# One layer of a hybrid decoder: each 1 MB weight tile loaded as two halves of its columns

**Profiler page.** The page is one execution under the profiler, slowest core; times in us unless marked ns, Lnnn a source line. Parts: engine busy times, 40 slices in busy tenths (PEclk is TensorE's granted clock), DMA queues, the critical chain, the costliest instruction groups (busy, mean ns, idle before and its releaser), DMA issues.

```text
span 386.4 us, 4769 instructions; the slowest of 8 cores (380.6 to 386.4 us)
## 1 busy us (share of the span) xinstructions
PE 365.6 (95%) x1706; PEld 250.9 (65%) x1706; DVE 305.6 (79%) x447; ACT 245.2 (63%) x318; POOL 45.2 (12%) x78
## 2 busy tenths in 40 slices
PE   7999999999999999999999989977999999989994
PEld 4988686867778888768668667633665655545331
DVE  0665987769897805898888988999999999999721
ACT  3465653778775508778777949764567897867311
POOL 1010002040505000501404103110000000000000
PEclk9999999999999999999999999996999999999998
DMA  7993385423536110539259566868499999998961
GB/s 214 322 361 123 123 298 180 165 122 109 219 109 220 60 48 19 215 109 345 91 217 329 173 198 255 327 204 346 142 322 345 349 365 348 354 330 301 303 262 27
DMA packets 13382, 86.46 MB, mean 224 GB/s; under 512 B 1496, under 2 KB 2152, under 8 KB 3375
## 3 DMA queue, kind: packets, MB, share of 16 engines
q1 hardware_dynamic: 12649, 85.63, 63.2%
q10 hardware_dynamic: 710, 0.53, 0.5%
HBM read 85.36 MB, written 0.26 MB: 222 GB/s over the span
## 4 chain that ended last, share of the span: by engine, by line
DVE 48%; PE 37%; issue 7%; ACT 7%; ACTq 1%; POOL 0%; DVEq 0%; POOLq 0%
DVE w_lo L881 24%; PE bank L1318 6%; PE bank L1578 5%; PE bank L1313 5%; PE bank L1314 5%; DVE xc L1016 3%; DVE u_c L1237 3%; ACT w_hi L553 3%; PE bank L1388 3%; PE bank L1392 3%; PE bank L1389 3%; PE bank L1296 3%; DVE l L1040 2%; DVE f_t L996 1%; DVE pq L996 1%
## 5 line engine op out<-in xcount | busy, mean ns | idle before, releaser
L881 DVE TENSOR_TENSOR w_lo<-w_raw,w_hi 128x2048 fp32r<-128x2048 f32 x66 | 149.1, 2282 | 12.6 <-ACT w_hi L553 12.5
L553 ACT ACTIVATE w_hi<-w_raw 128x2048 fp32r<-128x2048 f32 x63 | 118.8, 1908 | 1.3 <-PE bank L1318 1.2
L1313 PE MATMUL bank<-w_hi,h_hi 128*66 128x512 f32 (+1 forms) x144 | 57.8, 401 | 0.0
L1314 PE MATMUL bank<-w_hi,h_lo 128*66 128x512 f32 (+1 forms) x144 | 56.6, 393 | 0.0
L1388 PE MATMUL bank<-h_hi,w_hi 128*128 128x512 f32 x128 | 51.4, 401 | 0.0
L1389 PE MATMUL bank<-h_lo,w_hi 128*128 128x512 f32 x128 | 50.4, 394 | 0.0
L1318 PE MATMUL bank<-w_lo,h_hi 128*66 128x512 f32 (+1 forms) x144 | 39.4, 395 | 1.8 <-DVE w_lo L881 1.8
L1313 PE MATMUL bank<-w_hi,g_hi 128*66 128x512 f32 x88 | 34.8, 396 | 0.3 <-issue 0.3
L1314 PE MATMUL bank<-w_hi,g_lo 128*66 128x512 f32 x88 | 34.6, 393 | 0.0
L1392 PE MATMUL bank<-h_hi,w_lo 128*128 128x512 f32 x128 | 32.4, 395 | 0.0
L1318 PEld LDWEIGHTS bank<-w_lo,h_hi 128*66 128x66 f32 (+1 forms) x144 | 22.6, 159 | 13.4 <-DVE w_lo L881 3.8
(11 more groups left out here) (190 smaller groups left out, 552.7 us busy)
## 6 DMA issues: line engine op xcount, KB each, us to landing
w_raw<-weights_dram SPq DMA_DIRECT2D x77, 1024.0 KB, 7.1
x_in<-x_dram SPq DMA_DIRECT2D x4, 512.0 KB, 11.3
lru_w<-lru_w_dram SPq DMA_DIRECT2D x1, 1024.0 KB, 19.5
v_own<-v_tm ACTq DMA_DIRECT2D x2, 132.0 KB
x<-x_dram SPq DMA_DIRECT2D x1, 264.0 KB
g_post<-gains_dram SPq DMA_DIRECT2D x1, 264.0 KB
g_pref<-gains_dram SPq DMA_DIRECT2D x1, 264.0 KB
valid<-there_dram SPq DMA_DIRECT2D x1, 256.0 KB, 19.5
```

The costliest lines, as they stand in the source:

```text
L553: A(w_hi[PART_SLOT[n]][:, :], w_raw[RAW_SLOT[n]][:, :], ACT.Copy).then_inc(hi_ready, 1)
L881: V.tensor_tensor(w_lo[PART_SLOT[n]][:, :], w_raw[RAW_SLOT[n]][:, :], w_hi[PART_SLOT[n]][:, :].bitcast(F32), ALU.subtract).then_inc(lo_rea ...
L1313: MM(psum, xh, part_of(w_hi, n, k), start=first, stop=False)
L1314: return MM(psum, xl, part_of(w_hi, n, k), start=False, stop=False)
```

**Starting point.**

| what | value |
|---|---|
| median of 3 runs | 387.36 us (387.16 to 388.36) |
| the profiled execution | 388.14 us; span of its slowest core 386.4 us |
| spans of the 8 cores | 380.6 to 386.4 us, granted TensorE clock 0.984 to 0.990 |
| busy: TensorE, VectorE, ScalarE | 95%, 79%, 63% |
| DMA | 86.46 MB in 13382 packets, mean 224 GB/s |
| weight tiles | 77 transfers of 1024 KB, median 7.1 us from issue to landing |

**Computes.**

```python
h = rmsnorm(x, norm_pre_mix)                       # x: 512 x 1024, f32
xa, ga, q, fz, vi, og, gate_a, gate_b = split(h @ w_in)     # w_in: 1024 x 8192
ya = rg_lru(causal_dwconv(xa)) * gelu(ga)          # per-block gates, a scan over tokens
yb = norm(hgrn2(q, fz, vi)) * silu(og)             # chunked linear attention
mix = sigmoid(gate_a) * (ya @ w_branch_a) + sigmoid(gate_b) * (yb @ w_branch_b)
x = x + rmsnorm(mix @ w_out, norm_post_mix)
u_gate, u_val = split(causal_dwconv(rmsnorm(x) @ w_up))     # w_up: 1024 x 5632
x = x + rmsnorm((gelu(u_gate) * u_val) @ w_down, norm_post_ffn)   # w_down: 2816 x 1024
```

**Change tried.** Each tile is fetched by two transfers of 128 x 1024 f32 (512 KB, 4 KB in each partition), first the left columns, then the right ones. Both go to the same buffer, on the same queue, and count on the same semaphore, so every reader now waits for 32 increments for each tile instead of 16. The wait ahead of a tile's issue stays as it was and stands before the first half alone.

```diff
-                sp.dma_start(w_raw[RAW_SLOT[n]][:, :], wts[n]).then_inc(w_landed[RAW_SLOT[n]], 16)
+                for c in range(2):
+                    half = slice(WT // 2 * c, WT // 2 * c + WT // 2)
+                    sp.dma_start(w_raw[RAW_SLOT[n]][:, half], wts[n, :, half]).then_inc(w_landed[RAW_SLOT[n]], 16)
...
-                act.wait_ge(w_landed[RAW_SLOT[n]], 16 * RAW_SLOT[:n + 1].count(RAW_SLOT[n]))
+                act.wait_ge(w_landed[RAW_SLOT[n]], 32 * RAW_SLOT[:n + 1].count(RAW_SLOT[n]))
...
-                dve.wait_ge(w_landed[RAW_SLOT[n]], 16 * RAW_SLOT[:n + 1].count(RAW_SLOT[n]))
+                dve.wait_ge(w_landed[RAW_SLOT[n]], 32 * RAW_SLOT[:n + 1].count(RAW_SLOT[n]))
...
-                pe.wait_ge(w_landed[slot], 16 * RAW_SLOT[:n + 1].count(slot))
+                pe.wait_ge(w_landed[slot], 32 * RAW_SLOT[:n + 1].count(slot))
```

**Predicted.** The prediction took VectorE's splitting to hold the weight stream, with the end as the closest place. Its terms summed to 0, with 0 to 0.5 us at the start: 387.6 us, range 386.4 to 390.4.

**Effect.** The kernel needs nearly the same time, 0.49% more.

| | before | after |
|---|---|---|
| median of 20 runs each | 388.02 us | 390.0 us |
| ratio to before, 95% interval | | 1.0049 (1.0031 to 1.0067) |
| the profiled execution | 388.14 us, slowest span 386.4 us | 388.90 us, slowest span 387.0 us |
| spans of the 8 cores | 380.6 to 386.4 us | 383.4 to 387.0 us |
| first to last start of the `down` matmuls | 19.1 us on all 8 cores | 19.0 to 20.8 us, mean 19.7 us |

The change costs about 1.9 us (0.0049 x 388). The profiled execution after is one of the quicker ones (the single runs lie mostly between 388.3 and 391.2 us), so it shows less of the loss than the median has.

The account below looks back on a forecast made before the run.

Parts of the forecast that it names:

- no measurable change, 387.6 us: Whole kernel: the forecast time, with chance 0.63 of staying within 0.3% of the time before.
- VectorE holds the stream, not the other way round: Weight stream: SyncE waited 300 of 386 us for VectorE to free buffers; up stage demand 315 GB/s against 340 moved.
- The closest place is the end: Last stage: the last tile's eight matmuls begin at about 378.2 us, the DMA engines are idle from 374 us.
- The last tile has some 4 us to spare, the stream could lose 4.5%: End of weight stream: some 4 us spare after about 90 us at full share, so 4.5% before TensorE waits.
- 4 KB packets are no slower than 8 KB packets, so I count no loss: Weight stream: the first x window's 4 KB packets moved at 365 GB/s, no slower than later 8 KB packets; loss 0.
- the halved packets cost 8% when all eight cores pull at once: Saturated 90 us grow by 7.2 us, 4 of them slack, giving about 390.6 us; slower by over 0.3%: chance 0.25.
- 77 more issues are hidden: SyncE: 77 added issues of 0.33 us, 25 us spread over its waits, hidden wherever queue or ring is ahead.
- 0 to 0.5 us at the start: Start of the kernel, where the first tile is waited for: a possible loss of 0 to 0.5 us.

**Why the prediction was right in its range and wrong in its verdict.**

**Main cause.** Halving a tile's columns halves the packets to 4 KB and makes each transfer skip 4 KB of HBM after every 4 KB it reads. While busy, the stream moves 309 GB/s instead of 347 from 250 to 285 us, where the first tiles of the up stage are fetched, and 334 instead of 347 in the up stage itself. At the start of the last stage (`down`) 5.41 MB are still to come instead of 4.65. The last weight tile of the kernel, which used to land 3.3 us before TensorE wanted it, now has no slack on any core (0.2 us at most), and the last stage grows from 19.1 to 19.7 us on the mean core and to 20.8 us on the worst of the profiled execution. The kernel takes 1.9 us more, ratio 1.0049 (1.0031 to 1.0067). With the same halves, transfers and semaphores, but each half stored contiguously in HBM, it took 387.72 us, 1.0004 (0.9989 to 1.002) of the time before, and the last stage 19.1 us. So halving makes the slack thinner, and reading the halves at a stride of 8 KB in HBM turns that into lost time.

**The forecast "no measurable change, 387.6 us" missed; the range held.** 390.0 us lies in 386.4 to 390.4 us, near its upper end, but the ratio is clear of 1 and beyond the 0.3% that the forecast gave 63%.

**"VectorE holds the stream, not the other way round" was right up to the last stage.** With only the 44 tiles before the up stage halved, the time was 387.85 us (0.9995, 0.9983 to 1.0008), and VectorE's pace in the up stage asked for 315 GB/s, which 334 still serves. SyncE still waited 257 of 387 us for VectorE after the change.

**"The closest place is the end" was right.** With only the 33 up and down tiles halved, the loss was all there, and more (391.43 us, 1.0114, 1.0085 to 1.0142).

**"The last tile has some 4 us to spare, the stream could lose 4.5%" was the right kind of bound, sized too large.** It counted from the moment when the DMA engines went idle. A reader waits for the landing, and by landings the slack before was 3.3 us on the mean core and 2.6 on the tightest. 3.3 us of some 90 at full share is 3.7%. Nor was the share quite full: from 300 to 360 us it was 0.965 on the mean core, so there a transfer 3.7% slower (334 GB/s instead of 347) moved the same 20.1 MB. The bound holds for bytes delivered late and not for the rate while busy: with contiguous halves the rate fell by 4% and more in both stretches, and 1.5 us of slack were left.

**"4 KB packets are no slower than 8 KB packets, so I count no loss" is the step that failed.** It was read from the first window of the input x, which comes in 4 KB packets, and there from two microseconds of one core, core 3 (252 GB/s at share 0.69, so 365 GB/s). In the same two microseconds the other seven cores moved 282 to 334 GB/s while busy, 310 on average, far below the 347 of the later 8 KB packets. Core 2, in the columns us, busy by engine (count), PEclk, DMA share, GB/s:

```profile
2.00:4.00 2.00, 1.79 (x8) 1.79 (x9) 0.36 (x2) 0.08 (x1) 0.16 (x1) 1.00 0.95 268
```

By the medians of the packet records on core 2 two 4 KB packets take 318 ns (2 x 159) against 309 for one of 8 KB, 2.9% more; by the means it is 416 ns (2 x 208) against 370. On all cores the medians are the same from 300 to 360 us, at full share, so the rest is in a tail of slow packets. From 300 to 360 us the means over all cores are 390 ns (2 x 195) against 376, 3.7% more, and in the up stage the rate while busy fell by about as much with each layout tried. Halving without gaps (contiguous halves) took the slack from 3.3 to 1.5 us. Whether this part is due to the smaller packets or to the second transfer of each tile was not separated. The second transfer's own increments are a small part of it: 16 more packets of 4 bytes and 9 ns for each of 77 tiles, 11 us in the 6180 of 16 engines, 0.2%. The Trainium skill, "DMA: Bandwidth & Descriptors", section "Why small descriptors are slow (HBM only)", gives each packet a fixed overhead of about 3 cycles next to 32 bytes a cycle; as an estimate from that page, a 4 KB packet would lose 2.3% to it and one of 8 KB 1.2%. The trace agrees in direction, but both measured gaps (2.9% and 3.7%) are larger than the 1.2% between these two.

**HBM layout was no term of the sum at all.** From 250 to 285 us the strided halves moved 309 GB/s while busy and the contiguous ones 330 (two packets took 422 ns and 394 ns on average over all cores, one of 8 KB 374). From 250 to 300 us that is 14.0 MB with the change, 14.4 with contiguous halves and 14.7 before; at 331 GB/s the 0.7 MB are 2.1 us. This second part took the slack that was left. The strongest contrary case named in the forecast, "the halved packets cost 8% when all eight cores pull at once", had the side and the kind of mechanism, a slower stream that uses up the slack; its time of 390.6 us is only 0.6 us off. That nearness is in part luck: its size was about double in the up stage (3.7%) and too small before it (309 / 347, 11%), and it put the growth of the stream at 7.2 us, where the last tile landed 3.9 us later (18.2 instead of 14.3 us after the first `down` matmul).

**"77 more issues are hidden" was right for the time.** The contiguous halves have the same 77, at a ratio of 1.0004. The same page of the Trainium skill, section "Measured (HBM→SBUF, 128 partitions, SWDGE, issued from GpSimd)", advises transfers of 1 MiB or more. In this case's backlogged stream from SyncE, transfers of 512 KB with contiguous halves did not show in the time, though the rate while busy was 333 GB/s in the up stage instead of 347.

**"0 to 0.5 us at the start" was not resolved.** With the early tiles halved the mean core's span was 384.4 us over the timed runs, against 384.1 for the kernel before beside it, and the slowest core's time did not move.

**What stays open.** The rates from 250 to 285 us fit the idea that reads at a multiple of 8 KB collide (309 GB/s at strides of 8 and 16 KB, 332 at 12 KB), but only these strides were run. Why the stride of 16 KB, with the rates of the change in both stretches, still kept 0.7 us of slack and took 388.09 us (1.001, 0.9993 to 1.0026) is known in part. It moved more from 250 to 300 us (14.4 MB against 14.0), since its engines idled less, and had 0.12 MB less to fetch at the start of the last stage (5.29 against 5.41 MB), 0.4 us at 331 GB/s. The rest of the difference is open. So is why halving the late tiles alone costs 1.1%, more than twice the change, and whether packets or transfers cost the first part of the slack.

**What to carry to other kernels.**

Where a stream runs at full DMA share for a long stretch, ask how long before its reader the last piece lands, by landings and not by idle engines, and compare that with how many bytes the change makes late: here 3.3 us, about 1.1 MB at 331 GB/s, was all there was to lose. Count the idle share of the engines as reserve, as a slower transfer fills it first. If a transfer must be cut, cut it by columns and store each piece contiguously in HBM (387.72 us here, against 390.0 with gaps of 4 KB). The cut by partitions keeps packets long and pieces contiguous, and was by far the worst (437.35 us). A rate read from two microseconds of one core is no evidence for a stream under load on eight.

**What the runs showed of the hardware that had not been expected.**

Splitting the 128 partitions into 0 to 63 and 64 to 127, with packets left at 8 KB, cost 12.5%: 232 GB/s at full share on the slowest core (347 before, mean of the cores), and 562 ns for a packet on core 2 instead of 370. The Trainium skill, "SBUF — State Buffer", section "Door 1: The DMA port swizzle (why `[64,N]` ≈ `[32,N]`)", says that partitions 0 to 63 reach only 8 of the 16 DMA ports of SBUF. As an estimate, half of its 435 GB/s is 218. The trace agrees in size: 232 GB/s, somewhat more than this. Where the excess comes from is not shown; an overlap with the next half, which goes to other ports, would be one way.

Reading with gaps costs undivided packets too (8 KB of every 16 KB: 401 ns a packet instead of 370), and this left the time at 388.04 us. Halves of 4 KB at a stride of 16 KB kept the queue busy for 71.7% and took 388.09 us; with the same bytes at a stride of 8 KB it was 71.1% and 390.0 us. The share of busy time says little by itself.
